# State steps of the samples between projections, a norm in two tile groups, and zero products on TensorE in a one-core hybrid decoder step

**Profile.** The page is one execution under the profiler, slowest core; times in us unless marked ns, Lnnn a source line. Parts: engine busy times, 40 slices in busy tenths (PEclk is TensorE's granted clock), DMA queues, the critical chain, the costliest instruction groups (busy, mean ns, idle before and its releaser), DMA issues.

```text
span 2480.6 us, 23816 instructions
## 1 busy us (share of the span) xinstructions
PE 2066.1 (83%) x7692; PEld 1275.1 (51%) x7692; DVE 1563.6 (63%) x3580; ACT 680.7 (27%) x1720; POOL 668.5 (27%) x628
## 2 busy tenths in 40 slices
PE   5988799898999879998889789859767777777776
PEld 5755265587974656665544477537323322323322
DVE  2566523334212489998775589888876767676764
ACT  2433121233101244443333321022332222222221
POOL 0222112100000232233231234333434444443431
PEclk7999899798999989999989899979989999999999
DMA  5233522342554899999999989999999999999996
GB/s 184 99 141 120 201 78 85 125 145 84 161 188 138 334 367 324 345 350 375 411 339 354 339 312 415 416 405 409 416 401 420 420 420 420 415 421 419 416 419 271
DMA packets 152782, 750.33 MB, mean 302 GB/s; under 512 B 21225, under 2 KB 47401, under 8 KB 83922
## 3 DMA queue, kind: packets, MB, share of 16 engines
q0 software_dynamic: 74880, 545.29, 54.6%
q1 hardware_dynamic: 77778, 203.53, 22.9%
HBM read 717.62 MB, written 31.07 MB: 302 GB/s over the span
## 4 chain that ended last, share of the span: by engine, by line
PE 35%; DMA 23%; DVE 14%; issue 5%; ACT 2%; POOL 1%; DVEq 0%; ACTq 0%; POOLq 0%; SPq 0%
DMA t_rows<-in_experts,t_idx 18%; PE bank L2743 9%; PE bank L2410 6%; PE bank L2677 6%; DVE t_rows L2353 5%; PE bank L2443 3%; PE bank L2689 2%; DMA wring<-in_w_merge 2%; PE bank L2412 2%; DVE t_fin L2372 2%; PE bank L2413 2%; PE bank L2414 2%; DMA t_mixed<-yo_kept 1%; DVE t_mixed L2154 1%; DMA wring<-in_w_gla 1%
## 5 line engine op out<-in xcount | busy, mean ns | idle before, releaser
L1829 POOL DMA_INDIRECT t_rows<-in_experts,t_idx x520 | 582.6, 1120 | 1415.7 <-PE bank L2743 736.8
L2743 PE MATMUL bank<-t_rows,t_diag 128*128 128x512 f32 (+1 forms) x1528 | 743.4, 634 | 211.8 <-ACT t_diag L2072 211.7
L2353 DVE CUSTOM_DVE_ANT_0 t_rows<-t_rows,t_hn_cur 128x1024 f32<-128x1024 f32 x520 | 632.1, 1220 | 214.1 <-DMA t_rows<-in_experts,t_idx 208.4
L2743 PEld LDWEIGHTS bank<-t_rows,t_diag 128*128 128x128 f32 (+1 forms) x1528 | 290.5, 198 | 633.4 <-issue 327.2
L2072 ACT ACTIVATE t_diag<-ident,t_gg 128x128 f32<-128x128 f32 x374 | 131.2, 395 | 426.0 <-DVE t_gg L2360 424.9
L2410 PE MATMUL bank<-t_xs,wring 128*128 128x256 f32 x1024 | 235.6, 388 | 9.8 <-ACT t_last L1854 5.2
L2410 PEld LDWEIGHTS bank<-t_xs,wring 128*128 128x128 f32 x1024 | 197.7, 195 | 49.0 <-issue 18.9
L2372 DVE SCALAR_TENSOR_TENSOR t_fin<-t_rows,t_gg,t_fin 128x1024 f32<-128x1024 f32 x138 | 177.2, 1284 | 11.0 <-DVE t_fin L2372 0.5
L2677 PE MATMUL bank<-t_yoT,wring 128*128 128x264 f32 (+1 forms) x768 | 175.9, 387 | 5.4 <-issue 3.2
L2059 ACT ACTIVATE t_gel<-t_hid 128x2 f32<-128x2 f32 x260 | 52.9, 204 | 415.7 <-DVE t_hid L2353 414.9
L2677 PEld LDWEIGHTS bank<-t_yoT,wring 128*128 128x128 f32 x768 | 145.2, 191 | 32.6 <-DMA wring<-in_w_merge 5.6
(11 more groups left out here) (418 smaller groups left out, 2559.6 us busy)
## 6 DMA issues: line engine op xcount, KB each, us to landing
wring<-in_w_merge SPq DMA_DIRECT2D x80, 512.0 KB, 5.0
wring<-in_w_z SPq DMA_DIRECT2D x32, 512.0 KB, 5.6
wring<-in_w_query SPq DMA_DIRECT2D x32, 512.0 KB, 9.2
ring<-in_w_ssd SPq DMA_DIRECT2D x4, 3072.0 KB, 13.8
wring<-in_w_ssd SPq DMA_DIRECT2D x24, 512.0 KB, 7.7
t_rows<-in_experts,t_idx POOLq DMA_INDIRECT x520, 14.5
s_sst<-in_state_ssd SPq DMA_DIRECT2D x4, 2048.0 KB, 9.1
o_sssd<-s_sst SPq DMA_DIRECT2D x16, 512.0 KB, 2.6
```

The source lines that it names most:

```text
L1829: nc.gpsimd.indirect_dma_start(rows[:, n % RING, :], None, k.dram["experts"], bass.IndirectOffsetOnAxis(idx[:, u, s:s + 1], 0)).then_inc(r ...
L2353: nc.vector.tensor_tensor_reduce(out=v, in0=v, in1=hn_cur[:, r % 2, :], scale=1.0, scalar=0.0, op0=ALU.mult, op1=ALU.add, accum_out=hid[:, ...
L2743: last = nc.tensor.matmul(ps[bank][0:round_rows(r), :], diag[:, d % DIAGS, 0:round_rows(r)], rows[:, n % RING, D + half * 512:D + half * 5 ...
```

**Old kernel.**

| what | value |
|---|---|
| median of 3 runs | 2477.3 us |
| profiled execution, its own time | 2482.34 us |
| its span | 2480.6 us |
| TensorE busy (matmul) | 2066.1 us, 83% |
| VectorE busy | 1563.6 us, 63% |
| ScalarE busy | 680.7 us, 27% |
| granted TensorE clock, mean | 0.932 |
| DMA | 750.33 MB, 302 GB/s over the span |

**Task.**

```python
def hybrid_layer(x, ...):
    xn = rmsnorm(x, norm1_w)
    z, xbc, dt_raw, q, k, v, g, g_lr, merge = split(xn @ w_in)
    xbc_c = silu(conv4(hist, conv_w) + conv_b)           # 4 taps over time
    xs, bs, cs = split(xbc_c)
    dt = softplus(dt_raw + dt_bias); a = -exp(a_log)
    y, ssd_new = ssd_chunked(xs, dt, a, bs, cs, ssd_s)   # 4 groups; samples: s = decay * s + B x^T, y = C s
    y = rms((y + d_skip * xs) * silu(z)) * ssd_norm_w
    y_ssd = y @ w_ssd_out
    gk = log_sigmoid(g_lr @ gla_gate_up + gla_gate_b) / 16
    o, gla_new = gla_chunked(q, k, v, gk, gla_s)         # 4 heads; samples step their own states
    o = rms(o) * gla_norm_w * silu(g)
    y_gla = o @ w_gla_out
    x = x + (sigmoid(merge_a) * y_ssd + sigmoid(merge_b) * y_gla) @ w_out
    hn = rmsnorm(x, norm2_w)
    x = x + peer(hn, ...)        # 8 heads x 16 experts of 16384 per token: rows of expert_u, expert_v gathered
    ...
```

**Modification.** The norm waits for each input tile by itself, normalises tiles 0 and 1 first, and scales the others on ScalarE. TensorE runs 36 products on zeros until its first operands are there. In the SSD stage the samples' steps become eight entries of the order, with two tiles of the next group among them; in the last group, which has no next one, the first products of the GLA stage stand there ("ahead"). In the GLA stage's last head the state steps become pieces with the first four units of gate products among them, and the casts of their weights with them. Some stores and loads move within the DMA order.

```diff
 # stage_norm
+            for part, tiles in enumerate((range(0, 2), range(2, NT))):
+                for i in tiles:
+                    act.wait_ge(x_here[i], 16)
+                    nc.scalar.activation(xn[0:rows[i], i, :], x[0:rows[i], i, :], ACT.Square,
+                                         accum_out=ss[0:rows[i], i:i + 1]).then_inc(sq_done, 1)
+                act.wait_ge(ms_done, part + 1)
...
+            act.wait_ge(rec_done, 1)
+            for i in range(2, NT):
+                nc.scalar.activation(xn[0:rows[i], i, :], x[0:rows[i], i, :], ACT.Copy, scale=rs[0:rows[i], i:i + 1]).then_inc(xa_done, 1)
...
-            pe.wait_ge(k.consts_here, 16 * len(k.const_loads))
+            pe.wait_ge(zeroed, 1)
+            for i in range(36):
+                nc.tensor.matmul(ps[2][:, :], zeros[:, 0:P], zeros[:, :], start=True, stop=True)
+            pe.wait_ge(k.ident_here, 16)
 # ssd_order
-            order += tiles[i:i + 1] if i < STEPS - 1 else [("sprep", g, 0)] + tiles[i:]
-        order += [("off", g, STEPS - 1), ("back", g, STEPS - 1), ("sample", g, 0)]
+            order += tiles[i:i + 1] if i < STEPS - 1 else [("sprep", g, 0)] + tiles[i:i + 2]
+        order += [("off", g, STEPS - 1), ("back", g, STEPS - 1)]
+        samples = [("sample", g, b) for b in range(NSAMP)]
+        a, b = tiles[4:] if tiles else [("ahead", g, 0), ("ahead", g, 1)]
+        order += samples[0:1] + [a] + samples[1:3] + [b] + samples[3:] + ([] if tiles else [("ahead", g, 2)])
 # stage_ssd, TensorE
+                elif kind == "ahead":
+                    if i == 0:
+                        pe.wait_ge(tile_evac, GROUPS * CT)
+                        for kt in range(KD):
+                            last = nc.tensor.matmul(ps[2][0:RANK, 0:ACOLS], k.wglr[:, kt, :], k.xnT[:, kt, 0:ACOLS], start=kt == 0, stop=kt == KD - 1)
+                        last.then_inc(k.glr_ready, 1)
+                    else:
+                        if i == 1:
+                            wait_block(pe, k, FIRST["gla"])
+                        w = k.ring[FIRST["gla"] % 2][:, 0:KD * (2 * DK + DV)].rearrange("p (k c) -> p k c", k=KD)
+                        for kt in range(KD):
+                            last = nc.tensor.matmul(ps[i - 1][:, 0:ACOLS], w[:, kt, DK * (i - 1):DK * i], k.xnT[:, kt, 0:ACOLS], start=kt == 0, stop=kt == KD - 1)
+                        last.then_inc(k.proj_ready, 1)
 # gla_order
+        if h + 1 < GH:
+            for a, b in zip(steps, proj(h + 1)):
+                order += [a, b]
+        else:
+            samples = [("piece", h, b) for b in range(NSAMP)]
+            order += [("split", 0, 0), ("split", 1, 0)] + steps[:-1] + samples[0:1] + [("gate", 0, 0)] + samples[1:3]
+            order += [("split", 2, 0), ("gate", 1, 0)] + samples[3:5] + [("split", 3, 0), ("gate", 2, 0)] + samples[5:]
+            order += [("split", 4, 0), ("gate", 3, 0), ("split", 5, 0)]
 # stage_gla, TensorE
+                elif kind == "gate":
+                    u = h
...
+                    pe.wait_ge(k.w_lo, u + 1)
+                    for a in range(4):
+                        for kk in range(2):
+                            w = slice(kk * 512 + a * P, kk * 512 + (a + 1) * P)
+                            hi, lo = k.whl[:, u % 2, 0, w], k.whl[:, u % 2, 1, w]
+                            first, final = u == 0 and kk == 0, u == 3 and kk == 1
+                            nc.tensor.matmul(ps[2 + a][:, 0:HCOLS], hi, k.xhl[:, 0, 2 * u + kk, :], start=first, stop=False)
+                            nc.tensor.matmul(ps[2 + a][:, 0:HCOLS], lo, k.xhl[:, 0, 2 * u + kk, :], start=False, stop=False)
+                            last = nc.tensor.matmul(ps[2 + a][:, 0:HCOLS], hi, k.xhl[:, 1, 2 * u + kk, :], start=False, stop=final)
+                    last.then_inc(k.unit_used, 1)
 # stage_gla, ScalarE
+                elif kind == "split":
+                    n = h
+                    act.wait_ge(k.w_here[n % WR], 16 * (n // WR + 1))
+                    if n >= 2:
+                        act.wait_ge(k.unit_used, n - 1)
+                    nc.scalar.copy(k.whl[:, n % 2, 0, :], k.wring[:, n % WR, :]).then_inc(k.w_hi, 1)
 # tail: the tasks already done are left out of its order
+    done = {("zu", 0, u) for u in range(4)} | {("load", n) for n in range(2 * WR)} | {(kind, n) for kind in ("cast", "sub") for n in range(6)}
+    return [(cost, task) for cost, task in out if task not in done]
```

More of the change, by code:

```diff
@@ L139, in stage_norm @@
         decd = sb("n_decd", [NSAMP, NSAMP, HEADS])
-        x_here, sq_done, ms_done, rt_done, xn_done = map(sem, ("x_here", "sq_done", "ms_done", "rt_done", "xn_done"))
+        zeros = sb("n_zeros", [P, 512], BF16)
+        sq_done, ms_done, rt_done, xn_done, xa_done, rec_done, zeroed = map(
+            sem, ("sq_done", "ms_done", "rt_done", "xn_done", "xa_done", "rec_done", "zeroed"))
+        x_here = [sem(f"x_here{i}") for i in range(NT)]
         tr_done, ev_done, dt_raw, dt_lin = map(sem, ("tr_done", "ev_done", "dt_raw", "dt_lin"))
@@ L153, in _ @@
                 lo = SM + i * P if i < TILES else 0
-                sp.dma_start(x[0:rows[i], i, :], k.dram["x_all"][lo:lo + rows[i], :]).then_inc(x_here, 16)
+                sp.dma_start(x[0:rows[i], i, :], k.dram["x_all"][lo:lo + rows[i], :]).then_inc(x_here[i], 16)
+                if i == 0:
+                    sp.dma_start(k.ident[:, :], k.dram["c_ident"]).then_inc(k.ident_here, 16)
             for dst, src in ((w1[:, :], k.dram["norm1"]), (wdt[:, :, :], k.dram["wdt"]), (dtb[:, :], k.dram["dt_bias"]), (ea[:, :], k.dram["a_log"])):
@@ L163, in _ @@
         def _(act):
[L164 to L171, removed]
+            for part, tiles in enumerate((range(0, 2), range(2, NT))):
[4 more added lines that the diff above has]
+                act.wait_ge(ms_done, part + 1)
+                if part == 0:
+                    nc.scalar.activation(rs[:, ONE], rs[:, ONE], ACT.Sqrt).then_inc(rt_done, 1)
+                else:
+                    nc.scalar.activation(rs[:, 2:TILES], rs[:, 2:TILES], ACT.Sqrt)
+                    nc.scalar.activation(rs[0:SM, TILES:NT], rs[0:SM, TILES:NT], ACT.Sqrt).then_inc(rt_done, 1)
+            act.wait_ge(rec_done, 1)
+            for i in range(2, NT):
+                nc.scalar.activation(xn[0:rows[i], i, :], x[0:rows[i], i, :], ACT.Copy, scale=rs[0:rows[i], i:i + 1]).then_inc(xa_done, 1)
             act.wait_ge(small_here, 64)
@@ L188, in _ @@
         def _(dve):
+            nc.vector.memset(zeros[:, :], 0.0).then_inc(zeroed, 1)
+            dve.wait_ge(sq_done, 2)
+            nc.vector.tensor_scalar(rs[:, ONE], ss[:, ONE], 1.0 / D, EPS, ALU.mult, ALU.add).then_inc(ms_done, 1)
+            dve.wait_ge(rt_done, 1)
+            k.vlink(dve, nc.vector.reciprocal(rs[:, ONE], rs[:, ONE]))
+            for i in range(2):
+                dve.wait_ge(x_here[i], 16)
+                nc.vector.tensor_scalar(xn[0:rows[i], i, :], x[0:rows[i], i, :], rs[0:rows[i], i:i + 1], None, ALU.mult).then_inc(xn_done, 1)
             dve.wait_ge(sq_done, NT)
-            nc.vector.tensor_scalar(rs[:, 0:TILES], ss[:, 0:TILES], 1.0 / D, EPS, ALU.mult, ALU.add)
+            nc.vector.tensor_scalar(rs[:, 2:TILES], ss[:, 2:TILES], 1.0 / D, EPS, ALU.mult, ALU.add)
             nc.vector.tensor_scalar(rs[0:SM, TILES:NT], ss[0:SM, TILES:NT], 1.0 / D, EPS, ALU.mult, ALU.add).then_inc(ms_done, 1)
[L192 to L201, removed]
+            dve.wait_ge(rt_done, 2)
+            nc.vector.reciprocal(rs[:, 2:TILES], rs[:, 2:TILES])
+            nc.vector.reciprocal(rs[0:SM, TILES:NT], rs[0:SM, TILES:NT]).then_inc(rec_done, 1)
             dve.wait_ge(small_here, 64)
             for i in range(NT):
-                if i + 2 < NT:
-                    normed(i + 2)
                 spans = [(tile_cols(i), slice(0, P))] if i < TILES else [(slice(0, NMETA), slice(META0, SM)), (slice(S0, S0 + NSAMP), slice(0, NSAMP))]
@@ L375, in _ @@
                 load_block(sp, k, FIRST["ssd"] + g + 2)
-                for b in range(0, NSAMP, 2):
-                    sp.wait_ge(sst_done, NSAMP * g + b + 2)
-                    sp.dma_start(k.dram["o_sssd"][g, :, b:b + 2, :], sst[:, b:b + 2, :]).then_inc(sst_out, 16)
+                if g == GROUPS - 1:
+                    sp.wait_ge(tile_evac, GROUPS * CT)
+                    sp.dma_start(k.dram["o_sconv"], hist[:, :, :, 1:CONV, :]).then_inc(conv_out, 16)
+                    sp.dma_start(k.last_dram, last3[:, :, :, :]).then_inc(conv_out, 16)
                 sp.wait_ge(state_done, STEPS * (g + 1))
@@ L382, in _ @@
                 sp.dma_start(k.yo_dram[g, :, 0:TA, :], k.y[:, :, g * GW:(g + 1) * GW]).then_inc(y_kept, 16)
+                for b in range(0, NSAMP, 2):
+                    sp.wait_ge(sst_done, NSAMP * g + b + 2)
+                    sp.dma_start(k.dram["o_sssd"][g, :, b:b + 2, :], sst[:, b:b + 2, :]).then_inc(sst_out, 16)
                 sp.wait_ge(sy_done, g + 1)
```

(115 more changed lines are left out.)

62 lines of the change are left out of this document (35 added, 27 removed).

**Predicted.** TensorE and its in-order hand-overs were taken to bound the kernel up to about 800 us, then an unchanged gather-bound stretch; -11 - 2 + 19 + 4 = +10 us gave 2487 us, range 2466 to 2503.

**Outcome.** Change in run time: +0.85%.

The changed kernel takes 2503.99 us (2502.89 to 2506.58, 4 runs) against 2477.24 us (4 runs): a ratio of 1.0085 with a 95% interval of 1.0054 to 1.0116. This ratio is not the quotient of the two medians, which is 1.0108 and lies inside the interval: by the medians the kernel is 26.7 us slower, by the ratio about 21 us. 2487 us was forecast, and 2503.99 us lies 1 us above the upper end of the range.

A forecast was written before the change was run, and what follows sets the result against it.

The forecast's parts named there:

- the stall: State-space groups: each projection between state steps stalls TensorE about 3.1 us through its convolution on VectorE; six stalls, +19 us.
- what the clock takes behind the stalls: State-space groups: the low clock after such gaps, 0.50 for 5 us before, now partly falls on projections; +4 us.
- the norm: Norm stage: with two tiles squared first, transposes start near 10 us and the small products about 9 us sooner; -11 us.
- The 2 us that the zeros were to bring back: Norm stage: products on zeros were expected to bring back 2 us at most from the 96 small products' 15.11 us.
- the gate products ahead of the barrier: Last attention head into tail: they hide part of the 4.91 us idle, two early weight casts delay the head; -2 us net.
- the seam between the two mixers: Between the two mixers: put at zero, since the gate logarithms run with no projection left beside them.
- delays arrive at the end: Whole kernel: every microsecond won or lost in the first stages was taken to arrive at the end unchanged.
- the state-space groups: State-space stage: the part forecast as lost, +19 us for six stalls and +4 us for the clock.

**Why the prediction had the direction and the mechanism, and less than half of the size.**

**The main cause.** The changed kernel is 26.7 us slower because two projections of each of the first three state-space groups were put between the samples' state steps. VectorE walks the same order, so the projection's convolution stands ahead of the next state step on it: the step waits for the projection (TensorE), its eviction (ScalarE) and the convolution, though its own operands are there, and TensorE waits for the step. Six such waits of 3.31 us each, in a total of 20.3 us that TensorE waited for state steps in these groups (3.5 us before), and a lower clock, most of it behind them, lengthened the three groups from 172.45 us to 201.72 us. With the state steps in one run again and all else as changed, the groups took 166.32 us and the kernel 2468.99 us, 0.9941 of the kernel before on the same chip where the changed kernel stands at 1.0085. With the projections left where they were and only VectorE's convolutions moved behind later state steps, it took 2475.44 us, a ratio of 0.9967. So the order on VectorE is the main cause, and not the place of the projections on TensorE.

**Right: the stall.** The forecast took 3.5 us from the end of a projection to the product behind convolution and one more VectorE operation, less one spread of 0.39 us, as a stall of 3.1 us per projection, +19 us for six. The trace shows 3.31 us each, and TensorE's idle time in the three groups grew by 18.9 us. The Trainium skill says in "TensorE: Matmul & The Clock Gate", section "Architectural detail: the array is 16× 32×32, not 1× 128×128", that the queues of ScalarE and VectorE are strictly first in, first out; the trace agrees: VectorE stood idle for 9.14 us before the convolution, with the state step behind it ready.

**Too small: what the clock takes behind the stalls.** The forecast put this at +4 us for all groups, from one stretch of 5 us at a granted clock of 0.50 in the kernel before. TensorE's busy time in the three groups rose from 154.98 us to 165.33 us, 10.4 us, for the same products, as the granted clock, which is either 2.4 or 1.2 GHz, went from a mean of 0.94 of full speed to 0.90. The kernel with only VectorE's convolutions moved has the same order on TensorE; there the groups ran at 0.98 and 150.15 us busy, with 17.8 us less idle time and 15.2 us less busy time than in the changed kernel. Of these 15.2 us, 11.0 us lie behind the first wait of each group (15.44, 15.58 and 16.61 us busy from there on, 12.22 us each without the waits). Another 3.3 us lie ahead of it, behind waits of 1.4 to 1.5 us that both kernels have; why the clock fell there is open. So a stall of 3.31 us cost its length and about half of that again. The Trainium skill says on the same page, section "HAM oscillation — how this bites in real kernels", of a loop that waits for DMA between bursts of products, that such a wait brings the half clock back and the next burst starts slow. The trace agrees in four of the six waits: the first state product behind the wait took 1.76 to 1.88 us there; in the other two it still took 1.02 us, full speed, and the next one 1.85 and 1.88 us.

**Too large: the norm.** Forecast -11 us, measured 7.2 us at the first projection of the next stage (49.09 us for 56.30 us). The transposes started at 11.35 us, 1.4 us later than the 10 us assumed, and TensorE then waited 2.39 us because VectorE had the statistics of the second part of the tiles ahead of the eviction of the first: the same in-order effect, not seen in the forecast. The small products so began 6.6 us sooner and not 9. The 2 us that the zeros were to bring back from the 96 small products did not come: these took 15.11 us before, 14.45 us with zeros and 13.44 us in a run without them.

**Wrong in sign: the gate products ahead of the barrier.** Forecast -2 us. From the last head's first cumulative product (460.44 us for 438.56 us, 21.9 us late) to the tail's first wait for a square (27.2 us late) 5.3 us were lost. Two casts, which waited for their loads, stood ahead of the head's preparation on ScalarE and VectorE, and the wait for the prepared keys grew from 3.88 to 7.48 us (3.6 us, of which the forecast had a part). And the barrier was not hidden: TensorE waited 8.01 us where it had waited 4.91 us. About 6.2 us of this was the barrier itself, held by the last two weight casts: their loads were issued from 503.38 us on, behind the last head's stores, and ScalarE began to cast at 507.36 us; VectorE's subtractions ended at 510.96 us. The other 1.8 us were ScalarE's table load and its first evaluation of a gate, for which TensorE, with the gate products gone from behind the barrier, had no other work. With the gates in the tail again this stretch took 64.83 us instead of 71.77 us (66.47 us before the change), and the tail's first wait came 5.5 us earlier.

**Right: the seam between the two mixers.** Forecast zero, as the gate logarithms would run with no projection beside them; 21.0 us late before it, 20.3 us late behind it. The wait of 8.22 us at the barrier became one of 3.61 us, but TensorE then waited 9.23 us for ScalarE, which worked on the gate logarithms alone.

**Right in the main: delays arrive at the end.** The first gather of expert rows started 28.4 us late (839.13 us for 810.78 us), and the medians differ by 26.7 us. In the two profiled executions the difference at the end is 20.5 us; the execution profiled before (2482.34 us) was 5 us above its kernel's median. Some of a delay may also be made up: from the first gather to the end the three traced kernels whose gather began 21 to 28 us late took 1662.0 to 1666.4 us, the kernel before and the two others 1668.6 to 1669.8 us. These are single executions, and why is not shown.

The measured terms up to the tail's first wait are -7.21 (norm) + 28.23 (state-space stage up to its last group) - 0.77 (seam) + 1.63 (attention heads) + 5.30 (gates) = +27.18 us, where the forecast had +10 us. The terms that missed most are the gates (7.3 us), the state-space groups (28.2 us for 23 us, through the clock's part) and the norm (3.8 us); the 1.6 us of the attention heads were not in the forecast.

**What to carry to other kernels.**

When one list is the program order of several engines, an entry brings its work on every engine to that place: before an independent piece is put between two steps, look for what it drags onto the engine that the steps need, and give that engine an order of its own if need be. Fill only what is idle: in one run, the state steps left TensorE waiting 0.7 us in three groups for VectorE's steps (3.5 us in the kernel before), so there was next to nothing to win by placing projections among them. Work moved to the near side of a barrier brings its loads and its work on other engines along, and these can hold the barrier; it also leaves the far side without any. See what both sides then wait for.

**What the runs showed of the hardware that was not expected.**

A wait of 3.31 us on TensorE cost about one and a half times its length through the granted clock that followed: six waits, 19.9 us in sum, had 11.0 us of slower work behind them. The three groups with the steps in one run took 166.32 us at a clock of 0.98, and the kernel before, whose order on TensorE differs there only in the place of one wait (the order of some loads and stores differs too), 172.45 us at 0.94; why the clock fell in one and not in the other was not tried.

At the very start of the program the granted clock of the records and the durations do not agree. The window of the first transposes in the run without zeros (length, TensorE busy, granted clock, DMA share, GB/s):

```profile
11.50:15.30 3.80, 3.65 (x16) 1.00 1.14 309
```

It shows 1.00, while these 16 transposes took 3.65 us, against 1.94 us behind the zeros in a window that also shows 1.00. Which of the two misleads was not tried.
